# Dealing a decode batch's vector work and broadcast loads over the feed-forward steps of a hybrid decoder kernel

## What was changed

The recurrence's nine wide vector instructions and the 64 score instructions leave the ends of the steps. A step has four places for them, behind each of its first three convolutions and at its end; the recurrence takes one instruction a place from the end of step 5 on, the scores half a sample (four instructions) a place from the end of step 1 on. The five pairs of broadcast loads, formerly issued together at step 4, are issued one pair at a time between the slab loads of steps 4 to 6; the write-back of the new state moves from step 7 to step 8.

```diff
-            def ffn_up(i, used, first_used=False):
+            def ffn_up(i, used, between):
                 for a, tile in enumerate((2 * i, 2 * i + NF, 2 * i + 1, 2 * i + 1 + NF)):
-                    slab(a % 2, cols(w_up, tile), used=used if a > 1 or not first_used else True)
+                    slab(a % 2, cols(w_up, tile), used=used)
+                    if between and a == 1 and i in (5, 6):
+                        along(1 if i == 5 else 4)
...
-                    ffn_up(i, s)
+                    ffn_up(i, s, b == SAMPLE_IN)
+                    if b == SAMPLE_IN and i == 5:
+                        along(2)
...
+            def along(j):
+                for h in range(2):
+                    e.dma_start(wide[1 + j][64 * h:64 * h + 64, :],
+                                along_dram[h, j].rearrange("n k -> (n k)").unsqueeze(0).broadcast_to([N, 4 * B * N])
+                                ).then_inc(along_in[j], 16)
...
                 if i == 4:
                     e.wait_ge(s_row_in, c(s_row_in, 64))
                     e.wait_ge(y_done, c(y_done))
-                    for j in range(5):
...
+                    along(0)
+                if i == 5:
+                    along(3)
-                if i == 7:
+                if i == 8:
                     e.wait_ge(state_new, c(state_new))
...
-            def ffn_conv(i, sample):
+            def ffn_conv(b, i, sample):
...
+                    if a < 3 and b == SAMPLE_IN:
+                        state_step(4 * i + a)
+                    if a < 3 and b == SAMPLE_MIX:
+                        score_step(4 * i + a)
...
                     if b == SAMPLE_IN:
+                        state_step(4 * i + 3)
                         wkv_side(i)
                     if b == SAMPLE_MIX:
+                        score_step(4 * i + 3)
                         attention_side(i)
...
+            def state_step(n):
...
+                n -= 4 * 5 + 3
+                if n == 0:
+                    e.wait_ge(s_state, 16 * 16)
+                    along_product(0, state)
+                if n == 1:
+                    along_sum(W[8], 0)
+                if n == 2:
+                    e.wait_ge(along_in[1], 32)
+                    tt(state, state, along[1]).then_inc(vch, 1)
+                    e.wait_ge(vch, c(vch))
+                if n == 3:
+                    along_product(2, every(W[8]))
+                if n == 4:
+                    state_add(2)
+                if n == 5:
+                    along_product(3, every(zv))
+                if n == 6:
+                    state_add(3)
+                    e.sem_inc(state_new, 1)
+                if n == 7:
+                    along_product(4, state)
+                if n == 8:
+                    along_sum(W[7], 4)
+                    e.sem_inc(along_free, 1)
+
+            def score_step(n):
+
+                n -= 4 * 1 + 3
+                if not 0 <= n < 2 * B:
+                    return
+                b, m = n // 2, n % 2
+                i = CACHE_OF[b]
+                if m == 0:
+                    e.wait_ge(q_in[b % 3], 16 * (b // 3 + 1))
+                    e.wait_ge(cache_in[i], 16 * (b // NCACHE + 1))
+                for h in range(NXH):
+                    e.tensor_tensor_reduce(prod, wide[i][:, m * D + h * 256:m * D + h * 256 + 256],
+                                           qrow[b % 3][:, h * 256:h * 256 + 256], 1.0, 0.0, ALU.mult, ALU.add,
+                                           sscore[:, m, NXH * b + h:NXH * b + h + 1]).then_inc(vch, 1)
+                    e.wait_ge(vch, c(vch))
+                if m:
+                    e.sem_inc(q_free[b % 3], 1)
+                    e.sem_inc(cache_free[i], 1)
```

More of the change, by code:

```diff
@@ L1981, in one_block @@
                 for i in range(NF // 2):
-                    ffn_conv(i, sample)
+                    ffn_conv(b, i, sample)
                     if i:
@@ L2050, in wkv_inputs, with every, along_product, along_sum @@
                 tt(W[11], W[4], W[4]).then_inc(s_v2p, 1)
+            state = wide[0].rearrange("p (n k) -> p n k", k=N)
+            along = [wide[1 + j].rearrange("p (n k) -> p n k", k=N) for j in range(5)]
+            def every(t):
+                return flat(t).unsqueeze(2).broadcast_to([P, 4 * B, N])
+            def state_step(n):
+                def along_product(j, t):
+                    e.wait_ge(along_in[j], 32)
+                    tt(along[j], t, along[j]).then_inc(vch, 1)
+                    e.wait_ge(vch, c(vch))
+                def along_sum(t, j):
+                    e.tensor_reduce(flat(t), along[j], AX.X, ALU.add).then_inc(vch, 1)
+                    e.wait_ge(vch, c(vch))
+                def state_add(j):
+                    tt(state, state, along[j], ALU.add).then_inc(vch, 1)
+                    e.wait_ge(vch, c(vch))
+                n -= 4 * 5 + 3
[7 more added lines that the diff above has]
+                    tt(state, state, along[1]).then_inc(vch, 1)
+                    e.wait_ge(vch, c(vch))
+                if n == 3:
[12 more added lines that the diff above has]
+                    e.sem_inc(along_free, 1)
@@ new lines, in score_step @@
+            def score_step(n):
[11 more added lines that the diff above has]
+                                           sscore[:, m, NXH * b + h:NXH * b + h + 1]).then_inc(vch, 1)
+                    e.wait_ge(vch, c(vch))
+                if m:
+                    e.sem_inc(q_free[b % 3], 1)
+                    e.sem_inc(cache_free[i], 1)
+                    if b == B - 1:
+                        e.sem_inc(s_v2p, 1)
@@ L2052, in wkv_side @@
             def wkv_side(i):
[L2053 to L2057, removed]
                 if i == 1:
@@ L2078, in wkv_side @@
                     e.sem_inc(s_v2p, 1)
[L2079 to L2096, removed]
-                if i == 7:
[L2098 to L2103, removed]
+                if i == 7:
                     tt(W[11], zr_, W[5]).then_inc(vch, 1)
@@ L2132, in attention_side @@
             def attention_side(i):
[L2133 to L2147, removed]
                 if i == 5:
```

## What the kernel has to compute

```python
# mixer: RWKV-7 recurrence (8 heads x 64) beside a gated short convolution, then w_out
def step(S, inp):                       # one sample's state S is [8, 64, 64]
    r_t, d_t, k_t, v_t, a_t, b_t = inp
    Sa = jnp.einsum('bhvk,bhk->bhv', S, a_t)
    S = S * d_t[:, :, None, :] + Sa[..., :, None] * b_t[..., None, :] + v_t[..., :, None] * k_t[..., None, :]
    return S, jnp.einsum('bhvk,bhk->bhv', S, r_t)
# cross attention, 4 heads x 256, over 256 memory rows of each sample
s = jnp.einsum('bthd,bmhd->bhtm', q, mem_k) * (XHEAD_DIM ** -0.5)
# feed-forward: up-projection, causal convolution of 3 taps, gate, down-projection
up = xf @ P['w_up'][l]
upc, ffn_new = causal_dwconv(up, ffn_prev, P['ffn_conv_w'][l])
u, gt = jnp.split(upc, 2, axis=-1)
x = x + (jax.nn.silu(gt) * u) @ P['w_down'][l]
```

## Baseline

| what | before |
|---|---|
| median of three runs | 4423.4 us (4410.19 to 4423.57) |
| profiled execution | 4410.5 us, span 4408.8 us |
| TensorE matmul busy | 3954.4 us (90%) |
| VectorE busy | 2559.9 us (58%) |
| GpSimd busy | 1372.8 us (31%) |
| ScalarE busy | 1544.6 us (35%) |
| chain that ended last | PE 70%, DVE 17%, issue 4%, ACT 3%, DMA 2%, POOL 2% |

### Profiler output for the unedited kernel

One profiled execution on the slowest core, in us unless ns is written; L12 is line 12 of the kernel. 1 busy time (PEld: TensorE's weight loads), 2 busy tenths in 40 slices (PEclk: granted clock), 3 DMA queues, 4 the chain that ended last, 5 costly groups with the idle time before them and its releaser, 6 DMA issues.

```text
span 4408.8 us, 57157 instructions
## 1 busy us (share of the span) xinstructions
PE 3954.4 (90%) x21386; PEld 3200.2 (73%) x21386; DVE 2559.9 (58%) x4622; ACT 1544.6 (35%) x3295; POOL 1372.8 (31%) x881
## 2 busy tenths in 40 slices
PE   3699988989889998899979998889997999889997
PEld 2579966777667976577757896567774799667885
DVE  1235663668736663588763665356665456537775
ACT  1343333433334333333334333333333433333333
POOL 6233112335324112234314311123331431223442
PEclk9899999999989999899979999899998999999998
DMA  2321021343232012344322102122222300212332
GB/s 63 134 72 30 1 87 53 91 130 110 86 104 59 1 58 67 115 148 130 124 86 86 30 1 88 42 82 86 83 82 82 91 20 1 96 43 86 96 96 68
DMA packets 457443, 331.66 MB, mean 75 GB/s; under 512 B 18692, under 2 KB 421006, under 8 KB 454838
## 3 DMA queue, kind: packets, MB, share of 16 engines
q1 hardware_dynamic: 457166, 328.00, 24.4%
HBM read 306.43 MB, written 21.73 MB: 74 GB/s over the span
## 4 chain that ended last, share of the span: by engine, by line
PE 70%; DVE 17%; issue 4%; ACT 3%; DMA 2%; POOL 2%; DVEq 0%; SPq 0%; ACTq 0%; POOLq 0%
PE psum L659 69%; DVE xT L1483 2%; DVE xlo L1483 2%; PE psum L663 2%; DVE zr L1486 1%; DVE sev L2140 1%; DVE shifted L1483 1%; DVE ws L1483 1%; DVE stage L1483 1%; DMA wraw<-in_w_up 1%; POOL wlo L570 1%; DVE zr L1756 1%; POOL stage L494 1%; DVE S L1692 1%; ACT whi L1099 1%
## 5 line engine op out<-in xcount | busy, mean ns | idle before, releaser
L570 POOL TENSOR_TENSOR wlo<-wraw,whi 128x1024 fp32r<-128x1024 f32 x480 | 1166.8, 2432 | 2486.7 <-ACT whi L1099 2486.0
L659 PE MATMUL psum<-xhi,whi 128*128 128x512 f32 (+1 forms) x3136 | 1250.7, 399 | 96.3 <-DVE xlo L1483 62.0
L659 PE MATMUL psum<-xlo,whi 128*128 128x512 f32 (+1 forms) x3136 | 1221.8, 390 | 0.0
L659 PE MATMUL psum<-xhi,wlo 128*128 128x512 f32 (+1 forms) x3136 | 1218.7, 389 | 0.0
L1099 ACT ACTIVATE whi<-wraw 128x1024 fp32r<-128x1024 f32 x480 | 507.2, 1057 | 1184.6 <-PE psum L659 1078.0
L659 PEld LDWEIGHTS psum<-xhi,whi 128*128 128x128 f32 x3136 | 595.8, 190 | 295.6 <-issue 85.3
L659 PEld LDWEIGHTS psum<-xhi,wlo 128*128 128x128 f32 x3136 | 597.0, 190 | 123.2
L659 PEld LDWEIGHTS psum<-xlo,whi 128*128 128x128 f32 x3136 | 598.4, 191 | 112.3 <-issue 1.9
L1756 DVE TENSOR_SCALAR zr<-zr,fcw 128x512 f32<-128x512 f32 x176 | 338.0, 1920 | 280.7 <-ACTq L1242 275.3
L1483 DVE TENSOR_TENSOR xT<-xT,psum 128x512 f32<-128x512 f32 x416 | 285.7, 687 | 178.6 <-PE psum L659 128.6
L659 PE MATMUL psum<-ws 128*128 128x64 f32 (+1 forms) x2560 | 337.9, 276 | 0.0
(11 more groups left out here) (303 smaller groups left out, 4805.1 us busy)
## 6 DMA issues: line engine op xcount, KB each, us to landing
wraw<-in_w_up SPq DMA_DIRECT2D x176, 512.0 KB, 3.8
wraw<-in_w_in SPq DMA_DIRECT2D x104, 512.0 KB, 3.8
wraw<-in_w_down SPq DMA_DIRECT2D x88, 512.0 KB, 3.5
wraw<-in_w_out SPq DMA_DIRECT2D x32, 512.0 KB, 4.0
wraw<-in_wq SPq DMA_DIRECT2D x32, 512.0 KB, 4.0
wraw<-in_wo SPq DMA_DIRECT2D x32, 512.0 KB, 4.0
kkn_y<-in_x_prompt SPq DMA_DIRECT2D x4, 2048.0 KB, 9.1
xT_scratch<-xT SPq DMA_DIRECT2D x4, 2048.0 KB, 7.6
```

The costliest lines, as they stand in the source:

```text
L570: return e.tensor_tensor(wlo[i][:, :, :], wraw[i][:, :, :], whi[i][:, :, :].bitcast(F32), ALU.subtract).then_inc(lo_ready[i], 1)
L659: return e.matmul(out, lhsT, rhs, start=start, stop=stop)
```

## Measured

New time over old: 1.0037, so close to no change.

The changed kernel takes 4434.1 us (median of 14 runs, 4424.5 to 4443.7) against 4417.3 us for the kernel before in the same comparison: ratio 1.0037, 95% interval 1.0025 to 1.0048. It is slower by 0.37%; the two medians are 16.8 us apart. The profiled execution has a span of 4432.3 us.

A forecast was written before the change was run, and what follows sets the result against it. The first two blocks' feed-forward excesses over the fourth, 26.4 and 29.8 us, bounded the gain. 12 us won less 6 lost gave some 6 us, from 4423.4 to about 4417 us, range 4396 to 4436.

The forecast's parts named there:

- The first block's term: First block's feed-forward: broadcast loads dealt singly, mostly hidden, instead of a 22.37 us slab wait; gain about 12 us.
- The claim that dealing leaves VectorE's work as it was: Second block, steps with scores: VectorE is busy 33.37 of 37 us; dealing moves work without removing any.
- the size of the loop: Second block: release to release takes 38.5 us against 37, about 1.5 us lost in each of four steps.
- the other way: Both blocks: later release costs 6 us a step, single broadcasts delay five slabs 3 us each; near 4438; slower 0.18.

## Review

### Why the prediction was wrong

The forecast was 4417 us against 4423.4 for the kernel before: a gain of 6 us, the sum of 12 won in the first block and 6 lost in the second. Measured: 4434.1 against 4417.3 us, ratio 1.0037 (1.0025 to 1.0048), slower. The time lies inside the stated range of 4396 to 4436 us; the direction was wrong.

**The main cause.** A step has four places for scores, one behind each of three convolutions and one at its end. The change scores each second sample, and so frees the buffers of its query row and cache, only behind the third convolution of the next step, three places later than before. SyncE's queue issues in program order, and its waits for these buffers stand ahead of the next weight slab. The two longest grew from 5 to 12.4 us, TensorE waited 26.6 us for split slabs where it had waited 4.5, and the second block's feed-forward went from 393.2 to 420.5 us. With the same dealt scores begun three places earlier the stage took 395.2 us and the kernel 4406.4; with VectorE's program unchanged and only the loads issued behind the next slabs the stage took 402.1 us and the kernel 4411.9. Both remove the wait ahead of the slab. With it go 25.3 of the 27.3 us in the one and 18.4 in the other.

**The first block's term held.** Forecast: 12 us won, because five pairs of broadcast loads in a row had held a slab for 22.37 us, and single pairs would be hidden for the most part. Measured: 12.8 us (389.8 to 377.0). TensorE's waits for split slabs in that stage fell from 14.9 to 1.6 us, where the forecast had 14 falling to 2. With the scores put back to the ends of the steps, so that only this part of the change was left, the kernel took 4404.7 us, 0.26% faster than before. With the loads in a row again and all else of the change kept, a slab waited 24.10 us and the stage took 394.3 us: the loads are the gain. A gain from dealing the wide products was not seen.

**The claim that dealing leaves VectorE's work as it was, held too.** VectorE was busy 33.32 us in a step of 45.78 after, and 33.37 of 37 before. With the release three places earlier, the queue waited for no score and the stage still took 395.2 us against 393.2. With VectorE this full, moving its work about within the step gained nothing.

**The failed step is the size of the loop.** The mechanism, the queue's later release, was foreseen, with about 1.5 us lost in each of four steps, 6 in all. The loss was 27.3 us. The loop from one release to the next was put at 38.5 us; in the chain it is 45.8 us (from the query's issue at 1936.37 to the next at 1982.16). Its first half was right: 1.4 us of issues, 11.6 us until GpSimd begins its part of the slab's split, 2.4 us for that part. What follows was put at 23.2 us, three products on TensorE at 5.4 us each and 7 us for copy, convolution and score; it took 30.4 us, in these parts:

- The first product took 7.86 us, not 5.4. TensorE had stood idle for 9.10 us ahead of it, and the granted clock over it was 0.72 in the mean: it began at the lower level, 1.2 GHz, and ended at 2.4 GHz.
- ScalarE's split and copy took 1.7 us.
- Behind that it wasn't TensorE's pace that counted, but VectorE's: three convolutions with four scores each took 20.8 us (1961.34 to 1982.1), some 6.9 a place where TensorE asks for 5.4 (24 matmuls, 0.227 us apart). In these places four of VectorE's instructions ran 1.6 to 2.2 us longer than their like (2.13 against 0.50, 2.50 and 2.54 against 0.42, 2.97 against 0.76). The kernel before had five such in a step, of 2.2 to 2.8 us; so they are not new, but here they stand in the loop. The prediction had itself found VectorE busy for 33.37 of 37 us of a step, and yet counted this part of the loop by TensorE's pace.

The delay grows from step to step. Measured from the start of the stage, the slab behind the wait was issued 89.8, 126.5, 162.5 and 199.4 us in before, and 98.5, 144.3, 188.6 and 228.8 us after: 8.8, 17.8, 26.1 and 29.4 us behind. So each of the first three steps lost some 9 us, and the fourth 3, where 1.5 each were forecast.

The prediction had named the other way too: 6 us lost a step, and the single broadcasts still delaying five slabs by 3 us each, with an end near 4438 us. Its first half is what happened, larger still; its second half did not (1.6 us of waits for split slabs in the first block). That the measured 4434.1 us lies near its 4438 is luck: by its own terms, 24 us and 15 us lost against the 14 won, it adds up to about 4448 us.

A second consequence was not in the prediction at all: TensorE, which works through its program in order, meets the transposes of the samples' scores and waits for the last score, 6.4 us in the changed kernel and 7.4 us with the loads issued later. In that last kernel the stage stayed 7 us longer than with the scores put back to the ends of the steps (402.1 against 395.2 us), which fits that wait; it was not tested alone. The Trainium skill, in "PSUM — Partial Sum Buffer", section "Engine vs sequencer instructions", says that matmuls start and complete in program order; the trace agrees, with no weight product during those 6.4 us.

**What stays open.** Outside the two stages the profiled executions differ by up to 12 us between kernels that are the same there (3625.8 us before, 3634.8 after). The 16.8 us between the medians and the stages' 14.6 us agree within that. The parts of the longer loop are read from the chain; the next loop has like parts (a first product of 7.14 us, and VectorE's instructions of 2.13, 2.49, 2.55 and 2.96 us). How much of its 7.3 us the lower clock of the first product cost, and how much VectorE's places, was not tested by a run of its own.

### What to carry to other kernels

When work is moved to a later place on one engine, look first at what its end releases: here a wait in an in-order queue ahead of a prefetch closed a loop, and the loop's full length (45.8 us), not the extra wait, became the step. Sum such a loop with the durations of a saturated engine in it (6.9 us a place here), not with the pace of the engine that sets the undisturbed step (5.4). Spreading bulk loads between prefetches paid (TensorE's waits for split slabs fell from 14.9 to 1.6 us); spreading the vector work of a full engine did not (395.2 us dealt, 395.2 at the ends of the steps). If such work must be dealt, begin early enough that its last release comes no later than it did.

### What the runs showed of the hardware

TensorE's granted clock fell behind a stall. Ahead of it matmuls started 0.23 us apart; after 9.10 us without a matmul the first product (24 matmuls) ran at a mean granted clock of 0.72 and took 7.86 us. Its first matmuls start 0.43 us apart, which for 512 columns is the lower level of 1.2 GHz; from 1956.19 us on they start some 0.23 to 0.27 us apart, the level of 2.4 GHz. TensorE's timeline in the kernel after (start, duration, instruction, idle time ahead and its end):

```profile
1951.76 0.80 PE L667 MATMUL psum<-xhi,whi 128*128 128x512 f32 x1 [9.10 <-POOL wlo L578]
...
1953.21 0.63 PE L667 MATMUL psum<-xhi,whi 128*128 128x512 f32 x1
1953.63 0.63 PE L667 MATMUL psum<-xlo,whi 128*128 128x512 f32 x1
...
1956.46 0.39 PE L667 MATMUL psum<-xhi,wlo 128*128 128x512 f32 x1
1956.69 0.40 PE L667 MATMUL psum<-xhi,whi 128*128 128x512 f32 x1
```

A score instruction that VectorE does in 0.42 us took 2.50 us when it began during a GpSimd split and ended 0.3 us after it. VectorE's timeline and then GpSimd's, kernel after:

```profile
1966.16 0.42 DVE L2123 CUSTOM_DVE_ANT_0 sev<-ws,zr 128x256 f32<-128x256 f32 x1
...
1966.63 2.50 DVE L2123 CUSTOM_DVE_ANT_0 sev<-ws,zr 128x256 f32<-128x256 f32 x1
```

```profile
1966.23 2.61 POOL L578 TENSOR_TENSOR wlo<-wraw,whi 128x1024 fp32r<-128x1024 f32 x1 [3.05 <-ACT whi L1107]
```

The Trainium skill, in "SBUF — State Buffer", section "SBUF: two separate sides", says that a VectorE instruction with two SBUF inputs and a GpSimd instruction that reads SBUF exclude each other for the whole of the one that started first; this trace agrees, with 2.50 us against 0.42.

A 512 KB slab landed 3.8 us after its issue as a rule (median of the up-projection's loads), and 10.39 us after it when it was issued right behind one query row (512 KB) and two caches (1 MB each).
